# The second half of a group's first z tile, projected ahead of the wait for the last convolution

## The diff under test

In every group `project` for the second half of z tile 0 is called right behind the first half, ahead of the wait for `conv_done`. Before, it was called behind `part_a(g, 0)` and ahead of `start_states`. The number and the order of the halves stay as they were, and so does the program of the other engines.

```diff
                 project("x", s, 3, 1)
                 part = [(t, half) for t in range(4) for half in range(2)]
-                project("z", s, *part.pop(0))
+                tile_of("z", s, part.pop(0)[0])
+                part.pop(0)
 
                 pe.wait_ge(conv_done, 6 * (g + 1))
                 if g:
                     pe.wait_ge(d_done, UNITS * g)
...
                     mm = pe.transpose(fT[0:27, i * P:(i + 1) * P], cn[:, i, :], ident)
                 mm.then_inc(cn_tr, 1)
                 part_a(g, 0)
-                project("z", s, *part.pop(0))
                 start_states(g, {pair: part.pop(0) for pair in fill_pairs(g)})
                 part_b(g, 0)
                 part_a(g, 1)
```

## The computation

```python
def mamba2_mixer(u, conv_state, ssm_state, w_in, conv_w, conv_b, dt_bias, a_log, d_skip, norm_w, w_out):
    proj = u @ w_in
    z, xbc, dt = jnp.split(proj, [D_INNER, D_INNER + CONV_DIM], axis=-1)
    xbc_full = jnp.concatenate([conv_state.astype(xbc.dtype), xbc], axis=1)
    conv = lax.conv_general_dilated(xbc_full, conv_w[:, None, :], (1,), 'VALID', ...)
    xbc_act = jax.nn.silu(conv + conv_b)
    xs, Bm, Cm = jnp.split(xbc_act, [D_INNER, D_INNER + SSM_GROUPS * D_STATE], axis=-1)
    dtf = jax.nn.softplus(dt + dt_bias)
    A = -jnp.exp(a_log)
    y, final = ssd_chunked(xh, dtf, A, Bm, Cm, ssm_state, chunk)
    y = y + d_skip[:, None] * xh
    y = y * jax.nn.silu(z)
    y = group_rmsnorm(y) * norm_w
    return y @ w_out, new_conv, final
```

## Baseline

| what | value |
|---|---|
| median of 2 runs | 1161.26 us |
| lowest and highest | 1160.32 and 1162.2 us |
| the profiled execution's own time | 1159.2 us |
| its span | 1157.3 us |
| TensorE matmul busy | 1069.1 us (92% of the span) |
| VectorE busy | 620.9 us (54%) |
| ScalarE busy | 443.3 us (38%) |
| GpSimd busy | 362.5 us (31%) |
| mean granted TensorE clock | 0.957 of full |
| chain that ended last | PE 70%, DVE 14%, ACT 4%, DMA 4%, issue 3% |

### Its profile

How to read it: one execution, slowest core, us unless ns; L and a number is a source line. 1 busy time by engine, 2 the same in 40 slices (tenths; PEclk the granted TensorE clock), 3 DMA queues, 4 the chain that set the end, 5 groups by cost and what they waited for, 6 DMA issues and landing times.

```text
span 1157.3 us, 19046 instructions
## 1 busy us (share of the span) xinstructions
PE 1069.1 (92%) x7652; PEld 987.3 (85%) x7652; DVE 620.9 (54%) x1470; ACT 443.3 (38%) x778; POOL 362.5 (31%) x278
## 2 busy tenths in 40 slices
PE   6979999999999999978989999799989899898988
PEld 4879799979997999767979889798889888897868
DVE  4103541354225422557875667756686666866772
ACT  4224633364225522453343252242432334424252
POOL 2131333114221333126241443403334134341340
PEclk9989999999999999989988998998989889999989
DMA  6551122212212222012224413144222352223403
GB/s 194 189 158 56 37 95 64 82 60 74 78 56 92 73 76 77 19 37 66 68 85 142 125 58 119 38 113 146 76 84 73 95 164 77 82 75 113 128 1 88
DMA packets 135017, 102.23 MB, mean 88 GB/s; under 512 B 10322, under 2 KB 125188, under 8 KB 134736
## 3 DMA queue, kind: packets, MB, share of 16 engines
q1 hardware_dynamic: 116408, 92.37, 25.9%
q10 hardware_dynamic: 18520, 8.63, 2.7%
HBM read 88.26 MB, written 16.79 MB: 91 GB/s over the span
## 4 chain that ended last, share of the span: by engine, by line
PE 70%; DVE 14%; ACT 4%; DMA 4%; issue 3%; SPq 3%; POOL 1%; ACTq 0%; DVEq 0%; POOLq 0%
PE pp L946 17%; PE pp L948 16%; PE pp L947 16%; PE pT_ L1212 3%; PE pT_ L1166 2%; DMA w_raw_buf<-in_w_attn_in 2%; DVE cv L1582 2%; DVE cv L1603 2%; PE pS L1020 2%; PE pO L1222 1%; DVE cv L1580 1%; DMA seg<-a_scratch 1%; PE pO L1184 1%; PE pT_ L1219 1%; PE pO L995 1%
## 5 line engine op out<-in xcount | busy, mean ns | idle before, releaser
L528 POOL TENSOR_TENSOR w_lo_buf<-w_raw_buf,w_hi_buf 128x512 fp32r<-128x512 f32 x226 | 304.1, 1377 | 551.1 <-ACT w_hi_buf L591 480.3
L946 PE MATMUL pp<-h_hi,w_hi_buf 128*128 128x280 f32 x1296 | 404.7, 312 | 23.8 <-DVE rb L1556 15.8
L947 PE MATMUL pp<-h_lo,w_hi_buf 128*128 128x280 f32 x1296 | 386.0, 298 | 0.0
L948 PE MATMUL pp<-h_hi,w_lo_buf 128*128 128x280 f32 x1296 | 385.4, 297 | 0.0
L946 PEld LDWEIGHTS pp<-h_hi,w_hi_buf 128*128 128x128 f32 x1296 | 253.4, 196 | 35.7 <-issue 18.1
L947 PEld LDWEIGHTS pp<-h_lo,w_hi_buf 128*128 128x128 f32 x1296 | 253.8, 196 | 4.9 <-issue 4.3
L948 PEld LDWEIGHTS pp<-h_hi,w_lo_buf 128*128 128x128 f32 x1296 | 253.1, 195 | 0.0
L591 ACT ACTIVATE w_hi_buf<-w_raw_buf 128x2048 fp32r<-128x2048 f32 (+1 forms) x57 | 107.5, 1891 | 24.7 <-DMA w_raw_buf<-in_w_attn_in 12.4
L1397 DVE TENSOR_TENSOR x<-x,pp 128x280 f32<-128x280 f32 x128 | 56.6, 445 | 99.0 <-PE pp L948 98.5
L946 PE MATMUL pp<-og_hi,w_hi_buf 128*128 128x280 f32 x256 | 76.3, 298 | 5.1 <-DVE og_lo L1502 4.6
L946 PE MATMUL pp<-y_hi,w_hi_buf 128*128 128x280 f32 x256 | 76.8, 300 | 2.4 <-DVE x L1397 1.2
(11 more groups left out here) (282 smaller groups left out, 1767.9 us busy)
## 6 DMA issues: line engine op xcount, KB each, us to landing
w_raw_buf<-in_w_attn_in SPq DMA_DIRECT2D x16, 1024.0 KB, 5.1
w_raw_buf<-in_w_ssm_in SPq DMA_DIRECT2D x16, 1024.0 KB, 5.6
w_raw_buf<-in_w_attn_out SPq DMA_DIRECT2D x8, 1024.0 KB, 5.3
s_in<-in_state_ssm SPq DMA_DIRECT2D x32, 256.0 KB, 3.5
out<-s_in SPq DMA_DIRECT2D x32, 256.0 KB, 3.0
seg<-a_scratch ACTq DMA_DIRECT2D x16, 512.0 KB, 3.7
w_raw_buf<-in_w_ssm_out SPq DMA_DIRECT2D x8, 1024.0 KB, 6.3
w_raw_buf<-in_w_attn_in SPq DMA_DIRECT2D x8, 512.0 KB, 6.3
```

What stands on the lines that cost most here:

```text
L528: ins = pool.tensor_tensor(w_lo_buf[n % LO_SLOTS][:, piece], raw[n % RAW_SLOTS][:, piece], w_hi_buf[n % HI_SLOTS][:, piece].bitcast(F32), ...
L946: pe.matmul(dst, hi[:, k, cols], a_hi[:, k, tk], start=(k == 0), stop=False)
L947: pe.matmul(dst, hi[:, k, cols], a_lo[:, k, tk], start=False, stop=False)
L948: mm = pe.matmul(dst, lo[:, k, cols], a_hi[:, k, tk], start=False, stop=(k == depth - 1))
```

## Expected

The prediction took the TensorE-VectorE chain through `prepare` to bound the kernel where the change acts. A 1 us push in each of four groups, 4 us in all, with clock gain and loss offsetting, gave 1165 us, range 1159.5 to 1173 us.

## Measured

The kernel now needs 0.87% more time.

| | kernel before | kernel changed |
|---|---|---|
| median of the executions taken together | 1166.2 us (21) | 1176.18 us (22) |
| lowest to highest | 1154.5 to 1174.7 us | 1170.03 to 1181.56 us |
| ratio to before, 95% interval | | 1.0087, 1.0066 to 1.0108 |
| span of the profiled execution | 1157.3 us | 1174.4 us |

The change makes the kernel slower by 0.87%, some 10 us. The two executions from which the prediction started had a median of 1161.26 us; in the longer series beside the change the same kernel took 1166.2 us. The two profiled spans are 17 us apart, so they overstate the difference of the medians. The ratios, here and in the experiments, leave out executions more than 1.5% above the fastest of the same kernel, and they aren't the quotients of the printed medians, from which they differ by up to 0.0013.

The account below looks back on a forecast made before the run.

Parts of the forecast that it names:

- The bank: Moved z half, second group: cannot fill the first idle stretch; VectorE empties its bank at 749.92, so it runs about 750.1 to 753.3.
- The chain: Through `prepare`, in each of four groups: transposes start later, pushing everything behind back by 1 us, 4 us in all.
- The new idle stretch: Behind `part_a`: only eight state transposes (1.03 us) cover 4.2 us of `prepare`, so about 3 us of idle time return.
- The clock, the step that failed: Transposes and `part_a` may reach full clock, saving about 1.3 us a group; the new idle stretch can cost as much.
- the likeliest case: Whole kernel: chain pushed back 4 us over four groups, giving 1165 us; chance 0.95 of staying within 2%.
- The slowest case: Clock 0.50 on moved half (3.3 us more) and next half (2.5): nearly 7 us a group, about 1187 us; slower: 0.04.
- The sum: Over four groups: 1 us each from the chain through `prepare`, 4 us in all, with TensorE's work unchanged.

## Looking back

### Why the prediction was wrong

The main cause of the slowdown is the granted clock behind a new idle stretch of TensorE. With the second z half gone from behind `part_a`, TensorE waits 3.1 us for VectorE's `prepare`, which makes the operands of the outer products, in the second, third and fourth group; in the first it waits 3.75 us for ScalarE's exponentials and, one set of transposes later, 2.24 us for `prepare`. Its clock then falls, and the next stretch, up to the second pair of decode states, runs at 0.66 to 0.80 in place of 1.00: 7.6 us for 6.2 us in three groups, and 8.9 us for 6.2 us in the first (608.1 to 617.0, clock 0.66). Together that is 4.3 us + 2.7 us = 7.0 us. Shown by taking it away: with matmuls in these waits whose result nobody reads, 20 in each group and 24 more in the first, and nothing else altered, the ratio to the kernel before was 0.9995 (0.9968 to 1.0021) in place of 1.0087 (1.0066 to 1.0108), and the stretch took 6.20 us at 1.00 in all four groups, though the first outer product came as late as in the changed kernel.

One reservation: extra matmuls do more than the stages around them show. In the kernel before, 32 a group in the wait for the last convolution gave a ratio of 0.9939 (0.9914 to 0.9965), some 6 to 7 us, of which the stages of its trace account for 0.3 us. So the run shows that the clock around these waits is the cause; it doesn't show that the whole 0.92% lies in the four stretches.

The moments of the third Mamba-2 group in the profiled executions, in us after VectorE has emptied the second bank of x 3 (the last tile that it convolves in a group), from the timelines; in the last line this time up to the first matmul of `part_b`, the step behind the four pairs of decode states, summed over the four groups:

| | before | changed | changed, wait behind `part_a` covered | changed, both waits covered | before, convolution wait covered |
|---|---|---|---|---|---|
| transposes start | 2.34 | 4.79 | 4.78 | 3.27 | 2.33 |
| `prepare` starts | 5.28 | 6.47 | 6.46 | 4.95 | 4.25 |
| first outer product | 9.75 | 10.70 | 10.69 | 9.19 | 8.65 |
| second pair's outer product | 15.90 | 18.24 | 16.88 | 15.36 | 14.79 |
| `part_b`, four groups | 120.2 | 135.2 | 123.1 | 125.0 | 123.5 |

- **The bank.** The prediction said that the moved half can't fill the idle stretch, because VectorE empties its bank only between the two runs of taps. Right: it waited 2.3 us in three groups and 1.75 us in the first, 8.7 us in all.
- **The chain.** It said that the chain through `prepare` is pushed back by 1 us a group. The size was right for three groups (0.92, 0.95 and 1.18 us up to the first outer product), but by luck, for two misses cancel: the half took 4.7 us at a clock of 0.63 and not 3.3 us, so the transposes started 2.45 us later and not 1 us, and the transposes with `part_a` then took 1.7 us and not 3.0 us. The first group wasn't pushed back, since it waits for ScalarE's exponentials: its first outer product stood 13.05 us after the bank in both kernels.
- **The new idle stretch.** It said that about 3 us of idle time come back behind `part_a`. Right: 3.1 us in three groups, and 2.24 us behind 3.75 us of another wait in the first.
- **The clock, the step that failed.** It said that full clock on the transposes can pay part of the loss back, about 1.3 us a group, and that the new idle stretch "can cost as much", and it entered the two in its sum as nothing. The 1.3 us came, but the moved half's own 1.4 us at a clock of 0.63 used them up; both are part of the push by 0.95 us already. The fall behind the new idle stretch was in none of the terms of the likeliest case, though the prediction named it in its slowest one. It measured 1.4 us in three groups and 2.7 us in the first, more than the chain's push. The slowest case gave 3.3 us to the moved half and 2.5 us to the next one, where 1.4 us and 1.4 us were measured in three groups; its 6.8 us a group also add up to 1188.5 us and not to 1187 us.
- **The sum.** Predicted were 4 us, 0.3%. By the stages of the profiled executions, up to the second pair, it is 3.1 us for the chain and 7.0 us for the clock, 10.1 us or 0.9%, near the measured 0.87%. That the sum meets the result so closely is partly luck. With cover behind `part_a` the chain was as late as in the changed kernel, and yet the ratio wasn't above 1 beyond its interval. How much the later chain costs by itself stays open; with both waits covered it came 1.5 us a group earlier than with one, and the ratio hardly moved (0.999 against 0.9995). Nor do whole traces add up to the loss. The stretches from a group's `part_b` until VectorE empties the second bank of x 3 in the next group, whose code is the same, took 117.6, 119.6 and 114.4 us in the kernel before and 115.1, 117.3 and 117.0 us in the changed one, and what follows the last `part_b` 87.9 and 94.7 us. Counted from that bank to the same bank of the next group, the first two groups took as long as before within 0.3 us.
- **The base.** The time of 1176.18 us lies 3 us above the range of 1159.5 to 1173 us. The kernel before had a median of 1161.26 us in two executions and 1166.2 us in 21, so 5 us of the miss are the base. The ratio of 1.0087 on the first base would be 1171.4 us, which lies in the range, but 10 us above the kernel before and not 4 us.
- **What looked like a cause and isn't shown to be one.** In the changed kernel's trace the last group took 14.0 us at a clock of 0.59 where the kernel before took 8.6 us at 1.00. With the last group put back into the old order and the other three left in the new, this stretch again took 15.0 us at 0.54, and the ratio was 1.0071 (1.0043 to 1.0099). So the other three groups carry most of the loss, though the interval can't say how much. Those 5 us are most of the 7 us by which the two traces are further apart than the medians, but this is one execution of each.

The Trainium skill, page "TensorE: Matmul & The Clock Gate", section "HAM oscillation — how this bites in real kernels", describes matmul bursts with waits between them, after each of which the array starts again at the lower clock. The traces here agree for the waits in question: behind 3.1 us of waiting for `prepare` the next stretch ran at 0.80, and with matmuls in the wait it ran at 1.00.

### What to carry to other kernels

Work that stands behind a producer of operands may be doing two things: it hides the consumer's answer, and it keeps TensorE's clock up for what follows. Before a piece is moved into an earlier gap, look at when its own buffer comes free, at what is left to cover the place it leaves, and at the granted clock of the stretch behind both gaps; a gap that moves doesn't cost only its length. Where a gap can't be filled with useful work, matmuls without a reader are a quick test of what the clock costs there: here they were worth 0.6% to the kernel before, more than the stages next to them explain.

### What the runs showed of the hardware that was not expected

- The mean granted clock doesn't show this loss. In the executions on one chip it had a median of 0.948 for the kernel before and 0.948 for the change in three groups, yet the medians of the times were 1170.99 and 1179.28 us; and it had a median of 0.957 for both kernels with the change and covered waits, whose times were 1171.93 and 1170.69 us. The traces suggest that it matters whether the slow time lies on a wait or on work. Before, part of it lay in the wait for the convolution (0.76 over 747.7 to 752.2) and under `prepare`; after, on the moved half and behind `prepare`.
- The clock also fell, and stayed down, in a stretch in which TensorE was never idle: 15.00 us busy of 15.00 us at 0.54 (in the last group's pairs, with 128x4 products and transposes, but no z halves). The same instructions had 1.00 for 8.6 us in the profiled execution of the kernel before. Of the six profiled executions four had the slow stretch (14.0 us at 0.59, 14.4 at 0.57, 12.7 at 0.66 and 15.0 at 0.54) and two the fast one, and both orders of the last group are among the slow. What decides between the two wasn't tried.
